# Order of work where a token-mixing layer turns to its expert stage

### Which function is being tuned?

```python
mix = jnp.concatenate([o_conv, o_rwkv, o_nsa], axis=-1)
x = x + g1 * (mix @ w_out[l])
h2 = _rmsnorm(x, norm2_g[l]) * (1.0 + sc2) + sh2
x = x + g2 * _peer(h2, peer_wq[l], peer_k1[l], peer_k2[l], peer_u[l], peer_v[l])

def chunk(hc):                        # 128 tokens, 8 heads, 16 experts a head
    q = (hc @ wq).reshape(PEER_CHUNK, PEER_HEADS, PEER_QDIM)
    s1 = jnp.einsum('chd,nd->chn', q[..., :half], k1)
    s2 = jnp.einsum('chd,nd->chn', q[..., half:], k2)
    v1, i1 = lax.top_k(s1, PEER_TOPK)
    v2, i2 = lax.top_k(s2, PEER_TOPK)
    cand = (v1[..., :, None] + v2[..., None, :]).reshape(PEER_CHUNK, PEER_HEADS, -1)
    sc, ci = lax.top_k(cand, PEER_TOPK)
    e = (take(i1, ci // PEER_TOPK) * PEER_KEYS + take(i2, ci % PEER_TOPK))
    gw = jax.nn.softmax(sc, axis=-1)
    hid = jnp.einsum('chkd,cd->chk', u[e], hc)
    act = jax.nn.gelu(hid, approximate=False) * gw
    return jnp.einsum('chk,chkd->cd', act, v[e])
```

### What does the change do?

Program order changes on all engines, and with it three places in memory. TensorE forms the first head's query and key scores of tile 0 right after tile 0's transposes, ahead of the last output product; VectorE makes the first choice ahead of that product's residual and tile 1's norm. Both tiles' transposes use banks 4 and 5. ScalarE copies tile 0's activations to PSUM earlier, takes the first exponential ahead of the query copies and the first gelu ahead of the third query copy. VectorE takes the first dot products ahead of the second head's choice, and the second group's ahead of tile 1's first choice, with their weighing behind it. The first `peer_wq` chunk moves to rows that are `v` slots 0 to 4, is loaded later, after the output chunks and the last RWKV product, and GpSimd gathers all of the second group's `u` rows before the first `v` rows, which wait for the second head's query.

```diff
@@ -45,7 +45,7 @@
...
 EARLY = range(CH_MOD, CH_MOD + 6)
-EARLY_PLACES = [*EARLY, CH_PEER]
+EARLY_PLACES = [*EARLY, None, CH_PEER]
 RING_CHUNKS = [i for i in range(len(CHUNKS)) if i != SPARE and i not in EARLY_PLACES]
@@ -55,6 +55,11 @@
...
     return i + 1 if i < CH_IN else CH_IN + i - CH_MOD + 1
+def hT_bank(i, t):
+    return 4 + 2 * t if i == 0 else 4
@@ -393,7 +398,7 @@
...
-                                sp.wait_ge(z_ready, 1)
+                                sp.wait_ge(y_psum, 1)
                             elif n >= 2:
@@ -452,8 +457,6 @@
...
                                 load_chunk(EARLY[2 * n + j])
-                        if i == CH_OUT:
-                            load_chunk(CH_PEER)
                         if i in EARLY_PLACES:
@@ -462,6 +465,7 @@
...
                         if i == CH_PEER - 1:
+                            load_chunk(CH_PEER)
@@ -537,15 +541,20 @@
...
                         for k in range(GROUP):
-                            if g == 0 and k == 4:
-                                pool.wait_ge(streamed, B_PEER + 2)
                             gather(u_rows, u_ring, u_landed, u_used, g, k)
-                            if k == GROUP - 1 and g < NG - 1:
-                                copy_indices(g + 1)
-                            if g:
+                            if g == 0 and k == GROUP - 2:
+                                copy_indices(1)
+                            if g > 1:
+                                if k == GROUP - 1 and g < NG - 1:
+                                    copy_indices(g + 1)
                                 gather(v_rows, v_ring, v_landed, v_used, g - 1, k)
+                        if g == 1:
+                            pool.wait_ge(streamed, B_PEER + 2)
+                            for k in range(GROUP):
+                                if k == GROUP - 1:
+                                    copy_indices(2)
+                                gather(v_rows, v_ring, v_landed, v_used, 0, k)
                     for k in range(GROUP):
@@ -567,7 +576,7 @@
...
                             act.activation(hT3[:, 4 * b:4 * b + 4, t * P:(t + 1) * P],
-                                           bank[4 + 2 * t + b][:, :].rearrange("p (k s) -> p k s", k=4),
+                                           bank[hT_bank(i, t) + b][:, :].rearrange("p (k s) -> p k s", k=4),
                                            ACT.Copy).then_inc(hT_ready, 1)
@@ -761,13 +770,17 @@
...
                        .then_inc(kT_ready, 1)
+                    q_psum = [bank[2 + i][:, :].rearrange("p (i s) -> p i s", i=2) for i in range(2)]
+                    act.wait_ge(q0_psum, 1)
+                    act.activation(peer_q[0][:, :, 0:P], q_psum[0][:, :, 0:P], ACT.Copy).then_inc(q0_ready, 1)
+                    def h_copy(t):
+                        act.activation(h_psum[t][:, :], tok3[:, t, :], ACT.Copy).then_inc(h_copied, 1)
+                    h_copy(0)
                     act.wait_ge(x_added, 4)
...
                     root(1, 1)
-                    q_psum = [bank[2 + i][:, :].rearrange("p (i s) -> p i s", i=2) for i in range(2)]
-                    act.wait_ge(q0_psum, 1)
-                    act.activation(peer_q[0][:, :, 0:P], q_psum[0][:, :, 0:P], ACT.Copy).then_inc(q0_ready, 1)
                     hT_copies(1, 1, (0,))
@@ -784,11 +797,16 @@
...
-                    def experts(g, b):
+                    def gelu(g, b):
...
                                        ACT.Gelu).then_inc(gel_ready, 1)
+                    def experts(g, b, gelu_done=False):
+                        if not gelu_done:
+                            gelu(g, b)
                         act.wait_ge(act_ready, g + 1)
@@ -797,16 +815,13 @@
...
-                    def h_copy(t):
-                        act.activation(h_psum[t][:, :], tok3[:, t, :], ACT.Copy).then_inc(h_copied, 1)
+                    exponentials(1, slice(0, TOPK))
                     query_copy(0)
-                    h_copy(0)
                     query_copy(1)
-                    exponentials(1, slice(0, TOPK))
+                    gelu(0, 0)
                     query_copy(2)
                     for h in range(PEER_HEADS):
-                        experts(2 * h, 0)
+                        experts(2 * h, 0, h == 0)
                         if h < PEER_HEADS - 1:
@@ -851,7 +866,8 @@
...
                         dve.tensor_copy(hT3[:, 4:8, t * P:(t + 1) * P],
-                                        bank[5 + 2 * t][:, :].rearrange("p (k s) -> p k s", k=4)).then_inc(hT_ready, 1)
+                                        bank[hT_bank(i, t) + 1][:, :].rearrange("p (k s) -> p k s", k=4))\
+                            .then_inc(hT_ready, 1)
@@ -1168,7 +1184,8 @@
...
                     gain_and_scale(1)
-                    for n in range(B_OUT, B_PEER):
+                    def add_out(n):
                         t, i = (n - B_OUT) // 2, (n - B_OUT) % 2
@@ -1178,7 +1195,9 @@
...
                             normed(1, t)
-                    hT_copies(1, 1)
+                    for n in range(B_OUT, B_OUT + 3):
+                        add_out(n)
@@ -1237,7 +1256,7 @@
...
-                    def experts(g, b, t):
+                    def dots(g, b, t):
@@ -1249,12 +1268,18 @@
...
+                    def weigh(g, b):
                         gate(dve, "dve", v_used, GROUP * g + 1)
...
                             .then_inc(act_ready, 1)
+                    def experts(g, b, t):
+                        dots(g, b, t)
+                        weigh(g, b)
@@ -1269,15 +1294,25 @@
...
                     choose(0, 0)
+                    add_out(B_OUT + 3)
+                    hT_copies(1, 1)
                     normalise(1, slice(0, 1))
                     for h in range(PEER_HEADS):
-                        if h < PEER_HEADS - 1:
-                            choose(0, h + 1)
-                        experts(2 * h, 0, 0)
-                        choose(1, h)
-                        if h == PEER_HEADS - 1:
-                            dve.sem_inc(choice_ready, TG)
-                        experts(2 * h + 1, 1, 0)
+                        if h == 0:
+                            experts(0, 0, 0)
+                            choose(0, 1)
+                            dots(1, 1, 0)
+                            choose(1, 0)
+                            weigh(1, 1)
+                        else:
+                            if h < PEER_HEADS - 1:
+                                choose(0, h + 1)
+                            experts(2 * h, 0, 0)
+                            choose(1, h)
+                            if h == PEER_HEADS - 1:
+                                dve.sem_inc(choice_ready, TG)
+                            experts(2 * h + 1, 1, 0)
                         if h < PEER_HEADS - 1:
@@ -1302,7 +1337,7 @@
...
                                 kc = 4 * b + j
-                                ins = pe.transpose(bank[4 + 2 * t + b][:, j * P:(j + 1) * P],
+                                ins = pe.transpose(bank[hT_bank(i, t) + b][:, j * P:(j + 1) * P],
                                                    tok3[:, t, kc * P:(kc + 1) * P], ident[:, :])
@@ -1679,6 +1714,32 @@
...
+                    def query_products(h, t0, t1):
+                        for j in range(2):
+                            c0 = (h % 2) * 256 + j * P
+                            for k in range(KC):
+                                ins = mm(bank[2 + h % 2][:, j * SEQ + t0:j * SEQ + t1],
+                                         weights(CH_PEER + h // 2, k)[:, c0:c0 + P],
+                                         hT3[:, k, t0:t1], start=(k == 0), stop=(k == KC - 1))
+                        return ins
+                    def score_products(h, t, b):
+                        for i in range(2):
+                            at = (2 * t + i) * P
+                            ins = mm(bank[b][:, at:at + P], peer_q[h % 2][:, i, t * P:(t + 1) * P],
+                                     peer_kT[:, i, :], start=True, stop=True)
+                        return ins
+                    def first_query():
+                        chunk_wait(pe, CH_PEER)
+                        pe.wait_ge(hT_ready, 2 * T + 2)
+                        pe.wait_ge(x_added, 3)
+                        query_products(0, 0, P).then_inc(q0_psum, 1)
+                        pe.wait_ge(kT_ready, 1)
+                        pe.wait_ge(q0_ready, 1)
+                        score_products(0, 0, 1).then_inc(keys0_scored, 1)
                     pe.wait_ge(o_copied, T)
@@ -1698,6 +1759,7 @@
...
                             ins.then_inc(kT_psum, 1)
+                            first_query()
@@ -1707,22 +1769,6 @@
...
                         query_products(h, 0, SEQ).then_inc(streamed, 1)
-                    def query_products(h, t0, t1):
-                        for j in range(2):
-                            c0 = (h % 2) * 256 + j * P
-                            for k in range(KC):
```

(17 more changed lines are left out.)

### What does the profiler show before the change?

How to read it: one execution, slowest core, us unless ns; L and a number is a source line. 1 busy time by engine, 2 the same in 40 slices (tenths; PEclk the granted TensorE clock), 3 DMA queues, 4 the chain that set the end, 5 groups by cost and what they waited for, 6 DMA issues and landing times. The chain is left out here.

```text
span 2040.3 us, 18759 instructions
## 1 busy us (share of the span) xinstructions
PE 1662.0 (81%) x5683; PEld 885.4 (43%) x5689; DVE 1336.9 (66%) x3042; ACT 447.3 (22%) x1032; POOL 1026.9 (50%) x1198
## 2 busy tenths in 40 slices
PE   5998987888987777777769989868899777777776
PEld 2886745444432222222238867454444222222222
DVE  4885456988897644444349764579899975444443
ACT  1132322222222211111111333212222221111112
POOL 3000001777777777777330000037777777777772
PEclk9987989899999999999989889889999999999998
DMA  8770125999999999999796703079999999999996
GB/s 298 277 240 1 49 79 207 391 409 407 404 402 407 409 410 410 410 410 409 308 327 229 238 1 122 21 250 410 409 405 402 406 409 409 410 410 410 410 410 258
DMA packets 210035, 646.71 MB, mean 317 GB/s; under 512 B 19014, under 2 KB 30626, under 8 KB 209954
## 3 DMA queue, kind: packets, MB, share of 16 engines
q0 software_dynamic: 147456, 536.94, 66.4%
q1 hardware_dynamic: 62500, 108.81, 15.2%
HBM read 644.63 MB, written 1.05 MB: 316 GB/s over the span
## 5 line engine op out<-in xcount | busy, mean ns | idle before, releaser
L1742 PE MATMUL pair<-scratch,nsa 128*128 128x512 f32 x2048 | 982.6, 610 | 271.4 <-DMA scratch<-in_peer_v_dram,idx_cur 235.0
L1247 DVE CUSTOM_DVE_ANT_0 scratch<-scratch,pair 128x1024 f32<-128x1024 f32 x512 | 608.3, 1219 | 333.9 <-DMA scratch<-in_peer_u_dram,idx_cur 329.7
L1742 PEld LDWEIGHTS pair<-scratch,nsa 128*128 128x128 f32 x2048 | 356.9, 190 | 888.5 <-ACT nsa L796 472.9
L523 POOL DMA_INDIRECT scratch<-in_peer_u_dram,idx_cur x512 | 491.0, 959 | 179.2 <-issue 132.5
L523 POOL DMA_INDIRECT scratch<-in_peer_v_dram,idx_cur x512 | 484.6, 947 | 164.8 <-issue 122.1
L796 ACT ACTIVATE nsa<-ident,act_w 128x128 f32<-128x128 f32 x512 | 204.7, 401 | 918.8 <-PE pair L1742 890.9
L533 POOL COPY idx_cur<-idx_all 128x8 int32<-128x8 int32 x64 | 12.8, 200 | 617.4 <-DVEq L1228 617.2
L1349 PE MATMUL pair<-hT,wring 128*128 128x256 f32 x640 | 143.6, 387 | 1.0 <-DMA wring<-in_w_in_dram 1.0
L1349 PEld LDWEIGHTS pair<-hT,wring 128*128 128x128 f32 x640 | 124.3, 195 | 19.7 <-DMA wring<-in_w_in_dram 1.4
L1691 PE MATMUL pair<-wring,mixT 128*128 128x512 f32 x128 | 56.3, 595 | 5.4 <-DVE mixT L1146 3.7
L1715 PE MATMUL pair<-hT,wring 128*128 128x256 f32 x256 | 56.6, 379 | 0.0
(11 more groups left out here) (319 smaller groups left out, 1559.0 us busy)
## 6 DMA issues: line engine op xcount, KB each, us to landing
wring<-in_ada_w_dram SPq DMA_DIRECT2D x24, 1024.0 KB, 7.6
scratch<-in_ada_w_dram SPq DMA_DIRECT2D x24, 1024.0 KB, 11.2
wring<-in_w_in_dram SPq DMA_DIRECT2D x20, 1024.0 KB, 7.3
wring<-in_w_out_dram SPq DMA_DIRECT2D x8, 1024.0 KB, 13.8
wring<-in_peer_wq_dram SPq DMA_DIRECT2D x8, 1024.0 KB, 6.6
scratch<-in_peer_u_dram,idx_cur POOLq DMA_INDIRECT x512, 8.6
scratch<-in_peer_v_dram,idx_cur POOLq DMA_INDIRECT x512, 9.6
scratch<-in_peer_wq_dram SPq DMA_DIRECT2D x4, 1024.0 KB, 6.5
```

Source lines behind the costliest of these rows:

```text
L523: pool.indirect_dma_start(ring[:, k, :], None, table, bass.IndirectOffsetOnAxis(ap=idx_cur[:, at:at + 1], axis=0))\
L1247: dve.tensor_tensor_reduce(out=row, in0=row, in1=h_psum[t][:, :], scale=1.0, scalar=0.0, op0=ALU.mult, op1=ALU.add, accum_out=hid[:, b * G ...
L1742: ins = mm(bank[2 * t + c][:, :], diag[k % 2], v_ring[:, k, c * 512:(c + 1) * 512], start=False, stop=False, skip_group_check=True)
```

### What were the times without the change?

| | before |
|---|---|
| time, median of 3 (us) | 2038.7 |
| the profiled execution's own time (us) | 2041.98 |
| span in its profile (us) | 2040.3 |
| PE busy | 1662.0 us (81%) |
| DVE busy | 1336.9 us (66%) |
| ACT busy | 447.3 us (22%) |
| POOL busy | 1026.9 us (50%) |
| DMA moved | 646.71 MB, mean 317 GB/s |
| of it the gathers (q0) | 536.94 MB, 147456 packets |

### Did it help?

The edit hardly moved the run time (-0.29%).

The change makes the kernel faster: 2034.72 us (median of 12 runs) against 2039.11 us for the kernel before (12 runs). The ratio of the times is 0.9971, 95% interval 0.9962 to 0.998, which is 5.9 us (4.1 to 7.7); the two medians alone lie 4.4 us apart. The profiled execution has a span of 2035.4 us, before 2040.3 us.

What follows compares the result with a forecast made beforehand. Each layer's expert stage is bounded by 512 gathers of 0.5 MB at about 408 GB/s, counted from when they run gapless. 41st gather 2.3 us earlier plus 1 to 2 us: 3 to 4 per layer, twice: 6 us; 2033 us, range 2027 to 2039.

Steps and rivals of the forecast that it cites:

- most of the earlier start would not reach the end: Expert stage, each layer: first gather some 8.5 us sooner, but VectorE's third group of dot products starts only 1.5 to 2 us earlier.
- the gap forecast for 383 to 393 us: Expert stage's gathers: those for groups 0 to 2 are sent sooner, then stand still near 383 to 393 us.
- VectorE's sequence: VectorE: second choice 352 to 362 us, second dot products to 371, tile 1's first choice to 381, third choice to 392.
- The two terms of the sum: Per layer: 41st gather about 2.3 us earlier, plus 1 to 2 us from an empty DMA queue; together 3 to 4 us.
- The empty queue behind the gap: DMA queue at the 41st gather: found empty, where DMA was busy at 408 GB/s before; adds 1 to 2 us per layer.
- The strongest way to the other side: TensorE idles some 8 us before tile 1's transposes, clock halves, second query 4 us later; both layers 3 us behind, 2042 us.

### Why was the prediction right?

The forecast was 2033 us from 2038.7, 5.7 us less; measured were 5.9 us less by the ratio (0.9971, interval 0.9962 to 0.998), with medians of 2034.72 us and 2039.11 us. The mechanism came as forecast; two terms of it came out somewhat smaller, and one risk that was named came in small.

**The main cause.** An expert stage is 512 gathers of 0.5 MB, and in each layer of the changed kernel the last time that the DMA engines run dry is just before the 41st of them, which waits for VectorE's third group of dot products; behind it they move 399 to 410 GB/s in every slice of 51 us. This is that gather in the first layer; the brackets hold GpSimd's idle time ahead of it and what ended it, VectorE's dot products:

```profile
392.34 0.93 POOL L527 DMA_INDIRECT scratch<-in_peer_u_dram,idx_cur  x1 [9.30 <-DVE hid L1266]
```

Counted from the start of the run of 40 output matmuls ahead of the stage, the change moves the 41st gather from 101.6 to 99.9 us in the first layer and from 102.1 to 100.1 in the second, and the layer's last gather from 708.6 to 705.8 and from 708.4 to 705.6 us: 2.8 us in each layer, 5.6 us together, which agrees with the 5.9 us measured (4.1 to 7.7). That VectorE sets this and not the first gather was shown in both directions. With 2.9 us of VectorE's work taken out ahead of the third group (the instructions that turn tile 1's first choice into expert numbers) and the first gather unmoved, the kernel took 2027.23 us, some 7 us less than the change. With VectorE's order of the kernel before (the second head's choice ahead of the first dot products) and the first gather just as early, it took 2071.67 us.

**That most of the earlier start would not reach the end: right.** The first gather was forecast about 8.5 us sooner and is 9.2 us sooner by the same mark. Of these only 2.8 us reach the end of the layer. The rest is lost in the gap forecast for 383 to 393 us, measured on GpSimd as 9.30 us of waiting before 392.34 us, with the DMA engines down to 41 GB/s between 390 and 395 us.

**VectorE's sequence: right.** Second choice forecast for 352 to 362 us, measured 350.94 to 360.7; second dot products to 371, measured to 370.0; tile 1's first choice to 381, measured to 379.6; third group at 392, measured 390.33. All of it is 1 to 2 us early, and the output products of this execution start 2.1 us earlier. With that taken off, the second choice comes 1 us later than forecast, and the third group is 1.4 us (first layer) and 2.0 us (second) sooner, where 1.5 to 2 were forecast.

**The two terms of the sum: the right kind, both a little under the forecast.** The 41st gather was forecast 2.3 us earlier and is 1.7 and 2.0. Part of this is a row that was read too simply: the forecast let the third group of dot products release the 41st gather in the kernel before, but in its first layer that gather's row shows no wait for VectorE (`[0.30 <-issue]`). It started 2.31 us behind the group, and 2.00 to 2.01 us behind it in every layer of the six traces in which it did wait; VectorE was 0.3 us ahead there. The empty queue behind the gap was forecast at 1 to 2 us more. From the 41st to the last gather the first layer takes 607.0 us before and 605.9 after, the second 606.3 and 605.5: 1.1 and 0.9 us. The sum per layer was 3 to 4 us and is 2.8. Twice 3 to 4 us would have been 6 to 8; the forecast took the lower end, 6, and the traces show 5.6.

**The strongest way to the other side came, but small.** It was a granted clock at half while TensorE idles before tile 1's transposes, with the second query 4 us late and 2042 us in all. TensorE did idle 8.80 us, and the granted clock stood at 0.50 from 330 to 335 us, which is its lower level, 1.2 GHz, and at 0.66 to 340 us. Tile 1's transposes and the rest of the first query, in the kernel before and then in the changed one:

```profile
325.90 1.17 PE L1305 MATMUL pair<-ident,tok 128*128 128x128 f32 x8 [2.39 <-DVE tok L849]
327.85 4.95 PE L1715 MATMUL pair<-hT,scratch 128*128 128x128 f32 x32
```

```profile
332.26 1.97 PE L1340 MATMUL pair<-ident,tok 128*128 128x128 f32 x8 [8.80 <-DVE tok L864]
335.01 5.45 PE L1721 MATMUL pair<-hT,scratch 128*128 128x128 f32 x32 [0.78 <-DVE hT L868]
349.24 1.16 PE L1729 MATMUL pair<-conv,nsa 128*128 128x128 f32 x8 [0.69 <-ACT nsa L793]
```

The transposes are 0.8 us longer and the query 0.5 us (before, the clock was also low for a part of them, 0.68 from 325 to 330 us); the second query takes 7.07 us as before, with the clock at 1.00 again. From the transposes to the end of the second query it is 1.3 us more in the first layer and 1.2 in the second. These microseconds stand where they count: VectorE's first dot products end at 349.1 us, the second head's scores only at 350.40 us, and the second choice starts at 350.94 us.

**What the prediction did not weigh: three parts need each other.** It costed the change as a whole. With the query, scores and choice put back behind the last output product and all else kept, the kernel took 2040.24 us, as before the change (ratio 0.9999). With the first query weights in their old rows and the gathers in their old order it took 2056.75 us, and with VectorE's old order 2071.67 us. Whichever of the three is undone, nothing of the gain is left, and with two of them the kernel is much slower than before. The weights' place and the gathers' order were undone together, so what each of them is worth alone was not measured. The early choice makes rows land early, the free `u` slots let all eight of a group land, and the new order lets VectorE use them while the second head's scores are still being made.

**What stays open.** With VectorE's old order the kernel is 31 us slower than before, and the expert stages of its trace show 24. The rest lies in the token mixing. Its instructions are those of the changed kernel, and those of the kernel before but for the times at which weights are loaded. Its length goes with TensorE's granted clock. These are 70 us of the first layer's mixing, in the kernel before, in the changed one and in the one with VectorE's old order (stretch, its length, busy time and instructions of TensorE, its weight load, VectorE, ScalarE and GpSimd, then granted clock, DMA share, GB/s):

```profile
130.00:200.00 70.00, 61.85 (x358) 51.00 (x357) 49.56 (x98) 16.39 (x45) 0.00 (x0) 0.73 0.24 79
130.00:200.00 70.00, 59.29 (x375) 48.88 (x374) 50.88 (x103) 18.29 (x50) 0.00 (x0) 0.80 0.41 142
130.00:200.00 70.00, 65.16 (x335) 53.40 (x334) 47.48 (x92) 15.68 (x41) 0.00 (x0) 0.63 0.42 140
```

The granted clock is 0.73, 0.80 and 0.63 there, and the output matmuls start at 294.5, 292.4 and 297.9 us. In the second layer the same part of the mixing has 0.80, 0.76 and 0.73, and from the last gather to the output matmuls it takes 301.8, 304.7 and 306.7 us. Why the clock differs in this stretch isn't known. In the kernels before and after, these differences cancel to 0.8 us. With the weights and gathers in their old places and order, the kernel is 17 to 19 us slower than before and its expert stages show 13; its profiled execution was 11 us slower, with a mixing 2.4 us shorter, and the difference to the other executions stays open.

### What carries over to other kernels?

When a transfer-bound stage is to start sooner, look for the last gap in its stream of transfers and for the engine that closes it: here only an earlier end of that gap counted, and the earlier transfers before it mostly made it longer. Count that engine's work and its waits from its start to there, and ask of every reordering which of its waits it removes. An early result is worth something only if its consumer is idle, has the slots for it, and has it next in its program order; if one of these is missing, part of the change can be worse than none, as it was here by 17 to 31 us.

### What did the runs show of the hardware that was not expected?

A gap in the stream of gathers is paid back in part. The 41st gather lands 7.0 us after its issue in both layers of the kernel before, where the queue is full, and 4.1 to 4.3 us after it in the ten layers of the other five kernels, where a wait of 5 to 10 us stands ahead of it. In those ten layers the 472 gathers from the 41st to the last take 605.2 to 606.1 us; in the kernel before they take 607.0 and 606.3 us. So of the gap, 0.2 to 1.5 us come back.

The early gathers seem to share the DMA engines with weights. In the changed kernel four 1 MB loads of `peer_wq` are issued from 323.49 us to 325.00 us, just ahead of the first gather at 327.19 us; the last of them took 19.2 us to land. The rate was 396 to 407 GB/s from 330 to 345 us, so nothing was idle, but the `u` rows were ready for VectorE only about every 2.04 us (dot products at 337.87, 339.93, 341.97 and 344.01 us), and after that without a wait. That the weights took the rest of the rate is inferred from these times; no run without the loads was made.

The first gelu of the changed kernel waits for its table behind the second head's query copy, and VectorE waits 1.77 us for the gelu (only about 0.5 us of that holds up the second choice, whose scores are ready only at 350.40 us):

```profile
348.59 0.60 ACT L793 ACTIVATE nsa<-pair 128x512 f32<-128x512 f32 x1 [7.71 <-PE pair L1721]
349.21 1.28 ACT L803 ACT_TABLE_LOAD   x1
350.50 0.21 ACT L803 ACTIVATE gel<-hid 128x8 f32<-128x8 f32 x1
```

The load takes 1.28 us and the gelu starts 0.01 us behind it. The Trainium skill, in "ScalarE: Activation LUTs", section "What ACT_TABLE_LOAD costs", gives about 1283 ns for the load, which the trace agrees with, and about 1380 ns for a drain besides; here there is no such time, neither between this load and its gelu nor ahead of the load, which starts 0.02 us behind the query copy.
